# Row tile 0's values ahead of the query projections, decode attention a slot later, three constants behind the query weights

## The diff under test

The values of tile 0 (0, DVB) become unit 5 instead of 7, and the query units of a and z become 6 and 7 instead of 5 and 6. The mapping of visits to the three row buffers is adapted so that tile 0's buffer is reused first. The rows of tile 0 are loaded one issue earlier and rounded ahead of the second row mean. The loads of `pick`, `subw` and `lam` move behind the query weights. The decode slots follow the query slot, and the first cache loads and a few constants of decode move with them.

```diff
-        order = [(a, DKB), (z, DKB), (0, DKB), (a, DVB), (z, DVB), (a, DQ), (z, DQ), (0, DVB)]
+        order = [(t, b) for b in (DKB, DVB) for t in (a, z, 0)] + [(a, DQ), (z, DQ)]
...
-            at = self.last_of_visit[v - 3] + 1
+            at = self.last_of_visit[self.prior(v)] + 1
...
-        self.round_at.setdefault(0, []).append(2)
...
+    def buf(self, v):
+
+        return v % 3 if v < 3 else (v + 2) % 3
+
+    def prior(self, v):
+
+        return self.buf(v) if v < 6 else v - 3
...
+            load_x(2)
             load_rows(1)
-            load_x(2)
             load_rope(1)
             load_rope(2)
             g["load_weights"](sp, DVB)
             load_rows(2)
             sp.dma_start(droped[:], g["rope_d"][DEC_TILE]).then_inc(s_droped, 16)
+            load_rows(3)
+            g["load_weights"](sp, DQ)
             sp.dma_start(pick[:], g["pick_d"]).then_inc(s_more, 16)
             sp.dma_start(subw[:], g["subln_d"].to_broadcast([P, HD])).then_inc(s_more, 16)
             sp.dma_start(lam[:].rearrange("p a d -> p (a d)"), g["lam_d"].to_broadcast([P, 4 * DK])).then_inc(s_lam, 16)
-            load_rows(3)
-            g["load_weights"](sp, DQ)
...
-                if s in (4, 5):
-                    load_kc(s - 4)
-                if s in (6, 7):
-                    load_vc(s - 6)
+                if s in (5, 6):
+                    load_kc(s - 5)
+                if s in (7, 8):
+                    load_vc(s - 7)
...
             row_mean(0)
+            rows_high(2)
             row_mean(1)
...
-                if s == 8:
+                if s == 9:
                     act.wait_ge(s_lsum, 2)
...
-                if s == DEC_END + 6:
                     act.wait_ge(d_ss, 1)
...
             rows_low(1)
+            rows_low(2)
...
-                if s == 5:
+                if s == 7:
                     lambdas()
...
-                if s == DEC_END + 6:
-                    pe.wait_ge(d_sq, 1)
-                    nc.tensor.matmul(DT[:, 0:A], ones[:], osq[:], start=True, stop=True).then_inc(d_ss, 1)
                 if (wb := att_block(a, TURN)) is not None:
                     turn_probs(*wb)
                 if s < NU:
                     project(s)
+                if s == DEC_END + 5:
+                    pe.wait_ge(d_sq, 1)
+                    nc.tensor.matmul(DT[:, 0:A], ones[:], osq[:], start=True, stop=True).then_inc(d_ss, 1)
```

More of the change, by code:

```diff
@@ L502, in load_x @@
                 if v >= 3:
-                    sp.wait_ge(s_z, sch.last_of_visit[v - 3] + 1)
-                sp.dma_start(x_raw[v % 3][:], g["xt_d"][t].rearrange("p (k n) -> p k n", k=KT)).then_inc(s_x[v % 3], 16)
+                    sp.wait_ge(s_z, sch.last_of_visit[sch.prior(v)] + 1)
+                sp.dma_start(x_raw[sch.buf(v)][:], g["xt_d"][t].rearrange("p (k n) -> p k n", k=KT)).then_inc(s_x[sch.buf(v)], 16)
             def load_rows(m):
@@ L513, in load_rope @@
                 if v >= 3:
-                    sp.wait_ge(s_rope, sch.ropes_through(v - 3))
+                    sp.wait_ge(s_rope, sch.ropes_through(sch.prior(v)))
                 t = sch.visit_tile[v]
                 if v < DEC_TILE:
-                    sp.dma_start(rope[v % 3][:, 0:96], g["rope_d"][t][:, 192:288]).then_inc(s_rt[v % 3], 16)
+                    sp.dma_start(rope[sch.buf(v)][:, 0:96], g["rope_d"][t][:, 192:288]).then_inc(s_rt[sch.buf(v)], 16)
                 else:
-                    sp.dma_start(rope[v % 3][:], g["rope_d"][t][:, 0:192]).then_inc(s_rt[v % 3], 16)
+                    sp.dma_start(rope[sch.buf(v)][:], g["rope_d"][t][:, 0:192]).then_inc(s_rt[sch.buf(v)], 16)
             def load_kc(b):
@@ L752, in rows_high @@
             def rows_high(v):
-                act.wait_ge(s_x[v % 3], 16 * (v // 3 + (v < DEC_TILE)))
-                nc.scalar.activation(x_hi[v % 3][:], x_raw[v % 3][:], ACT.Copy).then_inc(s_hi, 1)
+                act.wait_ge(s_x[sch.buf(v)], 16 * (v // 3 + (v < DEC_TILE)))
+                nc.scalar.activation(x_hi[sch.buf(v)][:], x_raw[sch.buf(v)][:], ACT.Copy).then_inc(s_hi, 1)
             def dec_plain(b):
@@ L952, in rows_low @@
                 dve.wait_ge(s_hi, sch.loads(v))
-                nc.vector.tensor_tensor(out=x_lo[v % 3][:], in0=x_raw[v % 3][:], in1=x_hi[v % 3][:].bitcast(F32),
+                nc.vector.tensor_tensor(out=x_lo[sch.buf(v)][:], in0=x_raw[sch.buf(v)][:], in1=x_hi[sch.buf(v)][:].bitcast(F32),
                                         op=ALU.subtract).then_inc(s_lo, 1)
@@ L973, in terms @@
                 dve.wait_ge(s_z, n + 1)
-                dve.wait_ge(s_rt[v % 3], 16 * (v // 3 + 1))
+                dve.wait_ge(s_rt[sch.buf(v)], 16 * (v // 3 + 1))
                 dve.wait_ge(s_rs, sch.mean_no[tile] + 1 if v < DEC_TILE else TILES)
@@ L977, in terms @@
                     dve.wait_ge(s_rot, nr - 1)
-                rope_terms(Z[n % 2][:], t1[nr % 2], t2[nr % 2], rs[:, tile:tile + 1], rope[v % 3],
+                rope_terms(Z[n % 2][:], t1[nr % 2], t2[nr % 2], rs[:, tile:tile + 1], rope[sch.buf(v)],
                            HD // 2 if b in (RK, RQ) else DK // 2).then_inc(s_rope, 1)
@@ L1248, in project @@
                         pe.wait_ge(s_wlo, PIECES * b + 1 + k // (KT // PIECES))
-                    for q, (x, w) in enumerate(three(x_hi[v % 3], x_lo[v % 3], w_hi[i], w_lo[i])):
+                    for q, (x, w) in enumerate(three(x_hi[sch.buf(v)], x_lo[sch.buf(v)], w_hi[i], w_lo[i])):
                         last = nc.tensor.matmul(Z[n % 2][:], x[:, k, :], w[:, k * N:(k + 1) * N],
```

## The program it belongs to

```python
h = rmsnorm(x, norm_mix_pre)
z = h @ w_in                      # split into 7 blocks of 512 columns: rq rk rv rg dq dk dv
rq, rk = rope(rq), rope(rk)       # retention group, 4 heads
ro, state = retention_scan(state, rq, rk, rv, block_len)
dq, dk = rope(dq), rope(dk)       # differential attention, 4 heads of 2
do = diff_attention_core(dq, k, v, mask, lam, diff_subln, lambda_init)
x = x + rmsnorm(concat([silu(rg) * norm(ro), do]) @ w_out, norm_mix_post)
x = x + rmsnorm(square(relu(rmsnorm(x, norm_ffn_pre) @ w_up)) @ w_down, norm_ffn_post)
```

## Where the time went without the edit

| | before |
|---|---|
| time, median of 3 | 786.98 us |
| profiled execution: its own time | 788.76 us |
| profiled execution: span of its slowest core (7) | 786.9 us |
| spans of cores 0 to 7 | 782.5, 785.9, 780.1, 784.4, 781.6, 781.0, 782.1, 786.9 us |
| TensorE matmul busy | 760.9 us (97%) |
| VectorE, ScalarE, GpSimd busy | 386.8, 325.4, 170.1 us |
| chain that ended last, share of TensorE | 92% |

### Its profile

How to read it: one execution, slowest core, us unless ns; L and a number is a source line. 1 busy time by engine, 2 the same in 40 slices (tenths; PEclk the granted TensorE clock), 3 DMA queues, 4 the chain that set the end, 5 groups by cost and what they waited for, 6 DMA issues and landing times.

```text
span 786.9 us, 15762 instructions; the slowest of 8 cores (780.1 to 786.9 us)
## 1 busy us (share of the span) xinstructions
PE 760.9 (97%) x5207; PEld 646.8 (82%) x5207; DVE 386.8 (49%) x690; ACT 325.4 (41%) x697; POOL 170.1 (22%) x201
## 2 busy tenths in 40 slices
PE   4899999999999989999999999999999999999996
PEld 2677777777777778888888888887999999999995
DVE  3555432222353744436444355544759777744422
ACT  4442333333433432433333343534675465443420
POOL 0212212111120241222332224121233323200000
PEclk9999999999999999999999999999999999999998
DMA  8999877787848453233124212135663446545601
GB/s 254 256 264 269 268 236 258 234 258 246 281 100 165 143 142 88 84 118 87 45 86 124 67 60 68 69 115 181 216 214 109 142 181 214 175 160 202 207 9 55
DMA packets 63580, 126.87 MB, mean 161 GB/s; under 512 B 7440, under 2 KB 34960, under 8 KB 61328
## 3 DMA queue, kind: packets, MB, share of 16 engines
q1 hardware_dynamic: 63504, 125.86, 51.2%
HBM read 110.49 MB, written 15.35 MB: 160 GB/s over the span
## 4 chain that ended last, share of the span: by engine, by line
PE 92%; DVE 2%; issue 2%; DMA 2%; SPq 1%; POOL 1%; ACT 0%; DVEq 0%; POOLq 0%; ACTq 0%
PE bank L1250 47%; PE bank L1553 15%; PE bank L1837 12%; PE bank L1345 4%; PE bank L1316 3%; PE bank L1332 2%; DMA x<-xt 2%; PE bank L1294 2%; PE bank L1231 1%; PE bank L1283 1%; PE bank L1363 1%; PE bank L1387 1%; DVE w_lo L275 0%; PE bank L1372 0%; POOL rotated L687 0%
## 5 line engine op out<-in xcount | busy, mean ns | idle before, releaser
L1250 PE MATMUL bank<-w_hi,rows_hi 128*128 128x512 f32 x560 | 227.5, 406 | 0.1
L1250 PE MATMUL bank<-w_hi,rows_lo 128*128 128x512 f32 x560 | 219.8, 393 | 0.0
L1250 PE MATMUL bank<-w_lo,rows_hi 128*128 128x512 f32 x560 | 219.2, 391 | 0.0
L1250 PEld LDWEIGHTS bank<-w_hi,rows_hi 128*128 128x128 f32 x560 | 106.0, 189 | 31.2 <-issue 11.5
L1250 PEld LDWEIGHTS bank<-w_hi,rows_lo 128*128 128x128 f32 x560 | 105.7, 189 | 23.2
L1250 PEld LDWEIGHTS bank<-w_lo,rows_hi 128*128 128x128 f32 x560 | 106.1, 190 | 19.8
L687 POOL TENSOR_TENSOR rotated<-cos_term,sin_term 128x512 f32<-128x512 f32 x36 | 47.2, 1310 | 304.7 <-DVE sin_term L966 304.7
L275 DVE SCALAR_TENSOR_TENSOR w_lo<-w_raw,gains,w_hi 128x512 fp32r<-128x512 f32 x120 | 83.1, 759 | 36.0 <-ACT w_hi L261 27.0
L1553 PE MATMUL bank<-cols_hi,w_hi 128*128 128x260 f32 x320 | 90.6, 283 | 1.4 <-DVE cols_lo L1702 0.8
L1553 PE MATMUL bank<-cols_hi,w_lo 128*128 128x260 f32 x320 | 90.4, 282 | 0.0
L1553 PE MATMUL bank<-cols_lo,w_hi 128*128 128x260 f32 x320 | 90.2, 282 | 0.0
(11 more groups left out here) (207 smaller groups left out, 1064.0 us busy)
## 6 DMA issues: line engine op xcount, KB each, us to landing
w_raw<-wblk SPq DMA_DIRECT2D x100, 512.0 KB, 6.1
x<-xt SPq DMA_DIRECT2D x29, 512.0 KB, 4.2
x_rows<-xr SPq DMA_DIRECT2D x16, 512.0 KB, 8.7
cache_kT<-kct SPq DMA_DIRECT2D x8, 1024.0 KB, 7.9
cache_v<-vct SPq DMA_DIRECT2D x8, 1024.0 KB, 7.8
k_hi_scratch<-kT_hi_out SPq DMA_DIRECT2D x16, 256.0 KB, 5.5
k_lo_scratch<-kT_lo_out SPq DMA_DIRECT2D x16, 256.0 KB, 6.0
v_scratch<-v SPq DMA_DIRECT2D x16, 256.0 KB, 5.8
```

The source lines that it names most:

```text
L1250: last = nc.tensor.matmul(Z[n % 2][:], x[:, k, :], w[:, k * N:(k + 1) * N], start=(k == 0 and q == 0), stop=(k == KT - 1 and q == 2))
```

## A guess before measuring

TensorE was taken to bound the kernel, busy 760.9 of 786.9 us; about 1 us gained on the slowest core gave 786.0 us, range 781.5 to 790, or near 782 if the pause went from every core.

## Timing with the edit

New time over old: 1.0051, so slower.

The changed kernel takes 791.06 and 792.33 us; against the kernel before the ratio is 1.0051, 95% interval 1.0027 to 1.0076, so it is slower by some 4 us. In two more of its executions (848.80 and 890.68 us; the median of all four is 820.57 us) and in some of the experiments' the cores of one die or both ran at a lower mean granted clock (0.81 to 0.96 instead of about 0.99) and took longer; they are left out, and where a comparison has few others it goes by the cores that kept their clock.

The account below looks back on a forecast made before the run.

Parts of the forecast that it names:

- decode attention a slot later keeps its work and ends well before the kernel does: Decode attention, one slot later: claimed to keep its work and still end well before the kernel does, so no loss forecast.
- only the first 40 us can pay: Start of the kernel: core 7 loses 1.1 us before the first key transposes, a 2.78 us pause, then a slow unit pair.
- the move of the values itself is neutral: Values of tile 0 two units forward: removes no work; a projection unit takes 5.48 us wherever it stands in the order.
- the pause in the first 40 us: 2.78 us between two neighbouring decode matmuls on core 7, read as a waiting instruction fetch; may stay, move or go.
- The gain of about 1 us on the slowest core: Likeliest outcome: the tile 0 wait before the first key transposes, up to 1.1 us, shrinks, giving 786.0 us.
- The 6.90 us after the pause: Core 7 after the pause: a unit pair said to take 6.90 us instead of about 5.5, a loss of 1.4 us.
- The rival named for a slower end: Sooner query weights lengthen the pause by its size again, with its slow unit: 791 us; slower by over 0.5%, chance 0.18.

## Review

### Why the prediction was wrong

**The step that failed** was the sentence that decode attention a slot later keeps its work and ends well before the kernel does, so that only the first 40 us can pay. Work that is kept still needs a slot with room for it. Decode's tail had its place in slots in which VectorE had gaps; a slot later it meets the first attention block's maxima and the split of the next weights, and there VectorE and ScalarE set TensorE's pace. Its loads moved as well: just ahead of the first attention scores a 1 MB cache load now competes with the load of the next rows, and TensorE waits there too.

**The cause of the loss, shown:** decode a slot later alone, put into the kernel before with its old order of units, made it slower by a factor of 1.0101 (1.0063 to 1.0140), and from the first attention scores to the end the span took 549.7 instead of 545.0 us. The changed kernel needs 548.5 us for that stretch. With the new order kept and decode back in its old slots it needed 545.9 us, and TensorE's idle times there were those of the kernel before; four of its eight cores still showed the lower clock.

**The second place, ahead of the first scores.** From the start of unit 29's projection to the first scores the three profiles with decode in its old slots take 28.0 us on 22 of 24 cores, and 28.9 us at most. The five with decode late take 28.8 to 34.5 us, and TensorE waits there on 29 of 40 cores, up to 2.8 us at once. In each of the five the slowest core among those that count is the one that loses most here, with a stretch at the lower clock as well: 33.1 us on core 3 of the changed kernel. That the late decode does it is shown by the runs; that it does so through the cache load ahead of the rows is read from the traces.

**How it costs 3.5 us behind the first scores.** The profile gives three parts.
- About 1 us: VectorE joins eight decode blocks just ahead of the rope terms of unit 35, which then follow TensorE's scores by 1.37 instead of 0.38 us. The lateness passes through maxima, weight splits and exponentials. With four of the blocks joined a slot earlier TensorE's wait fell from 1.84 to 0.87 us. Of the changed kernel's 1.84 us, 0.74 us were there before, as a wait for the exponentials.
- Some 0.3 us more at the next wait (1.69 instead of 1.44 us), and 0.2 us of decode work that now lies behind the first scores (the three slots from there take 20.4 instead of 20.2 us).
- The lower clock, 1.6 us on a core with the shorter stretch of it, more on others. With decode back in its old slots, cores with it needed 10.9 us from the scores of slot 37 to those of slot 38 and cores without it 9.3 us, with the same waits. The changed kernel has it on every core, decode late alone too, the kernel before on none in this place; with the earlier join five of eight had it.

Moving ScalarE's squares of the decode output ahead of the exponentials changed nothing (ratio to the kernel before 1.0056, 1.0031 to 1.0081): TensorE then waited 1.64 us for the exponentials. ScalarE does keep its program order, the squares starting at 275.46 us, right behind the last exponentials, with their input ready since 268.4 us. By the Trainium skill, PSUM — Partial Sum Buffer, section "Engine vs sequencer instructions", the queues of ScalarE, VectorE and GpSimd are strictly first in, first out; the trace agrees. So the thing to look for was what makes the instructions ahead late, and that was the join on VectorE.

**What held.** The prediction said that the move of the values itself is neutral and that the pause in the first 40 us, read as a late instruction fetch, may stay, move or go. The pause went: of the profiles of all kernels here, the three with the old start show it on 9 of 24 cores, 0.6 to 3.3 us, the five with the new start on none of 40. But the start as a whole gained nothing that can be told from its scatter. The first scores begin at 238.0 us before and at 238.5 and 237.8 us in the changed kernel's two profiles. On one chip, with decode late in both, unit 29 begins at 208.9 us with the new order and at 208.8 us with the old. In the place of the pause there are waits for the rotated keys (to 1.4 us) and for the split value weights (to 2.3 us). The gain of about 1 us on the slowest core was forecast from one core's trace of a stretch that differs by 6 us from core to core. The 6.90 us after the pause were one unit of 24 matmuls, not a pair, much of it at the lower clock (40.8 to 44.2 us).

**The rival named for a slower end**, 791 us by a longer fetch pause, has nearly the measured time by luck: there is no pause.

**What stays open.** Why the clock falls at these idle times: with decode back in its old slots four of eight cores had the lower clock at the same idle of 0.75 + 1.4 us that left the kernel before without it, and there is no profile of the kernel before from the same chip. So it is not shown that the late decode alone brings the lower clock. That the cache load makes the rows late was not tested by moving that load alone. That the pause was an instruction fetch fits one instruction transfer in that stretch, and was not tested.

### What to carry to other kernels

Moving off-path work by a slot is not neutral because the work is the same: look, slot by slot, whether the engine that does it has a gap in the new slot, and which engine is the last to be ready there. Where TensorE already waits a little for another engine (0.74 us here), each further microsecond on that engine goes straight to the end, and the clock can take more than the wait. Follow the loads that move with the work as well: here one of 1 MB came to stand ahead of rows that were needed soon. Judge a change on many cores by a stretch that hardly scatters (here the 545 us after the first scores, within 1.4 us on eight cores), not by the slowest core's start, and ask what the change costs ahead of the mark: here 1.4 us on the mean (30.2 us, where cores without a wait take 28.8).

### What was not expected of the hardware

The granted clock fell to its lower level at two idle times of 1.84 and 1.69 us, with the engine busy on either side and for about 1.3 us of work between them: on core 4 at 278.8 us, as the second ended, on core 0 already at 275.6 us, as it began. With the join late in the kernel before, one core's clock fell 1.4 us after the end of a single idle time of 1.24 us. Such a fall cost 1.6 us or more, as much as the added idle itself.
